# Two attentions in one kernel: when the value bank is emptied, and what TensorE does before the last group

### What is the reference?

```python
# first block
scores = einsum('bnqkgd,bnskd->bnkgqs', qb, kb) + bias          # 6 heads, windows of up to 3 blocks of 128 keys
p = exp(scores - m); p = p / (sum(p) + exp(sink_l - m))
out = einsum('bnkgqs,bnskd->bnqkgd', p, vb)
y = concatenate([y_ssm, y_fft, y_att]) @ w_out
x = x + gt_m * rms_norm(y, g_post_mix)
# second block: 8 heads with windows of up to 2 blocks, 8 heads causal with up to 8 blocks
mix = concatenate([out_a, out_b])
att = mix @ w_out_2 + b_out_2
h = h + rms_norm(att, attn_post_g)
```

### Which lines change?

Four edits, in the code that both attentions share:

1. ScalarE calls `y_part` at the front of its turn, ahead of the exponential of unit m+2 and of the high half of unit m, in place of behind them.
2. VectorE calls `y_sum` behind the masking of unit m+3 and ahead of the low half of unit m, in place of behind it.
3. The last group of each attention gathers its values in bank 7 in place of bank 6 (`bank`), and doesn't wait for `at_ad`.
4. `out_pe` is called from `att_pe`, in two parts: the tiles 0 and 1 of the first chunk come ahead of the last group's values, the rest behind them. The first part waits until VectorE has taken all scores (`at_s`), since these tiles write the banks 0 to 3. The waits for `at_yl` are set per chunk. `rows_chunk_pe` takes a list of tiles, and counts `w_used` only with tile 3.

```diff
-        def rows_chunk_pe(e, g, b, lhs, free, first, end, p):
+        def rows_chunk_pe(e, g, b, lhs, free, first, end, p, tiles=range(4)):
...
-            for i in range(4):
+            for i in tiles:
...
-            mm.then_inc(S("w_used"), 1)
+            if tiles[-1] == 3:
+                mm.then_inc(S("w_used"), 1)
...
-        def out_pe(e, p):
-            done = 6 if p == 0 else 22
-            if p == 0:
-                e.wait_ge(S("gl_l"), 6)
-                e.wait_ge(S("gl_h"), 6)
+        def out_pe(e, p, tiles):
+            done, scored = (6, 48) if p == 0 else (22, 176)
             for grp in range(2):
                 for m in range(4):
+                    if tiles[0] == 0 and (grp, m) != (0, 0):
+                        return
                     g = NG_G[p][grp] + m
-                    if m in (0, 3):
-                        e.wait_ge(S("at_yl"), done - 2 if m == 0 and grp == 0 else done - 1 + grp)
-                    rows_chunk_pe(e, g, g % NBUF, from_tiles(2 * m, grp),
-                                  ("n_tmp", p * 8) if grp else ("at_ad", [2 * done - 1, 2 * done - 1, 2 * done - 1, 2 * done]),
-                                  m == 0, m == 3, p)
+                    if p == 0 and (grp, m) == (0, 0):
+                        e.wait_ge(S("gl_l"), 6)
+                        e.wait_ge(S("gl_h"), 6)
+                    if p and grp == 0:
+                        e.wait_ge(S("at_yl"), (6 + 2 * (2 * m + 2), done - 1)[m == 3])
+                    elif m >= 2:
+                        e.wait_ge(S("at_yl"), (2, done - 1 + grp)[m == 3])
+                    first = (grp, m) == (0, 0)
+                    free = ("n_tmp", p * 8) if grp else ("at_s", [scored] * 4) if tiles[0] == 0 else \
+                        ("at_ad", [2 * done - 1, 2 * done - 1, 2 * done - 1, 2 * done])
+                    rows_chunk_pe(e, g, g % NBUF, from_tiles(2 * m, grp), free, m == 0, m == 3, p, tiles if first else range(4))
...
+            def bank(self, g):
+                return 6 if g + 1 < self.n // 4 else 7
...
-                    wait(e, S("at_ad"), g_ + g)
+                    if g + 1 < s.n // 4:
+                        wait(e, S("at_ad"), g_ + g)
...
-                    mm = e.matmul(PS[:, 6, c], a.v[d.v_ver % 2][:, k, :], x[:, k - kb0, c], start=i == 0, stop=i == len(todo) - 1,
+                    mm = e.matmul(PS[:, s.bank(g), c], a.v[d.v_ver % 2][:, k, :], x[:, k - kb0, c], start=i == 0, stop=i == len(todo) - 1,
...
+            out_pe(e, 3 if s.z else 0, range(2))
             values(s.n // 4 - 1, 0, 1)
+            out_pe(e, 3 if s.z else 0, range(2, 4))
...
                 g = m // 4
+                if m % 4 == 0 and m >= 8:
+                    y_part(g - 2)
                 if m + 2 < s.n:
                     exps(e, s, a, m + 2)
                 high(m)
-                if m % 4 == 0 and m >= 8:
-                    y_part(g - 2)
...
                     score(m + 3)
-                low_(m)
                 if m % 4 == 0 and m >= 8:
                     y_sum(m // 4 - 2)
+                low_(m)
...
```

More of the change, by code:

```diff
@@ L2419, in y_part @@
                 r, o = (slice(h * HD, (h + 1) * HD) for h in (d.half, 1 - d.half))
-                e.activation(a.t[g % 2][r], PS[o, 6, :], ACT.Copy).then_inc(S("at_yp"), 1)
+                e.activation(a.t[g % 2][r], PS[o, s.bank(g), :], ACT.Copy).then_inc(S("at_yp"), 1)
             def y_high(g):
@@ L2485, in y_sum @@
                 r = slice(d.half * HD, (d.half + 1) * HD)
-                e.tensor_tensor(a.t[g % 2][r], PS[r, 6, :], a.t[g % 2][r], ALU.add).then_inc(S("at_ad"), 1)
+                e.tensor_tensor(a.t[g % 2][r], PS[r, s.bank(g), :], a.t[g % 2][r], ALU.add).then_inc(S("at_ad"), 1)
             score(0)
@@ L2676, in _ @@
                 att_pe(e, att_bi, mem_bi)
-                out_pe(e, 0)
                 for f, p in ((0, 1), (1, 2)):
@@ L2682, in _ @@
                 att_pe(e, att_ab, mem_ab)
-                out_pe(e, 3)
                 up_pe(e, 2)
```

### What did one profiled run look like?

How to read it: one execution, slowest core, us unless ns; L and a number is a source line. 1 busy time by engine, 2 the same in 40 slices (tenths; PEclk the granted TensorE clock), 3 DMA queues, 4 the chain that set the end, 5 groups by cost and what they waited for, 6 DMA issues and landing times.

```text
span 3459.4 us, 41117 instructions
## 1 busy us (share of the span) xinstructions
PE 3214.1 (93%) x15279; PEld 2632.4 (76%) x15279; DVE 1821.0 (53%) x2645; ACT 1223.5 (35%) x2301; POOL 1760.5 (51%) x1335
## 2 busy tenths in 40 slices
PE   6978889799999999999999999979998999999987
PEld 3865578577777787788887888868876888887875
DVE  6779772888885125655541231177627555532133
ACT  3135372444442123443421230177614343412132
POOL 3331046655556576644565733353267554476652
PEclk8989999999999999999999999999999999999998
DMA  5534425322323432223335334546342233245232
GB/s 192 119 100 140 124 62 180 132 83 74 125 76 141 188 122 85 80 86 116 91 136 193 121 114 134 179 102 153 85 165 71 76 91 111 80 175 207 97 127 86
DMA packets 307714, 416.72 MB, mean 120 GB/s; under 512 B 59623, under 2 KB 231850, under 8 KB 306388
## 3 DMA queue, kind: packets, MB, share of 16 engines
q1 hardware_dynamic: 239768, 242.51, 23.8%
q10 hardware_dynamic: 62812, 154.67, 11.9%
q0 software_dynamic: 4960, 17.22, 1.5%
HBM read 326.88 MB, written 93.75 MB: 122 GB/s over the span
## 4 chain that ended last, share of the span: by engine, by line
PE 72%; DVE 14%; ACT 5%; issue 4%; DMA 2%; POOL 1%; ACTq 1%; SPq 0%; DVEq 0%; POOLq 0%
PE PS L900 63%; PE PS L2351 3%; PE PS L2367 2%; PE PS L2335 1%; DVE cset L1337 1%; DVE cset L1335 1%; DVE ss L1213 1%; DVE pt L769 1%; DMA w_raw<-ffn_w_down 1%; PE PS L836 1%; DVE h_lo L894 1%; DVE cset L1449 1%; ACT act L743 1%; ACT cset L1413 1%; DVE h_hi L892 1%
## 5 line engine op out<-in xcount | busy, mean ns | idle before, releaser
L1241 POOL TENSOR_TENSOR sl<-ss,sh 128x512 fp32r<-128x512 f32 x300 | 436.1, 1460 | 477.2 <-ACT sh L1228 476.0
L290 POOL TENSOR_TENSOR w_lo<-w_raw,w_hi 128x512 fp32r<-128x512 f32 x460 | 642.7, 1428 | 16.0
L286 POOL CAST w_hi<-w_raw 128x2048 fp32r<-128x2048 f32 x115 | 226.7, 1971 | 654.8 <-DMA w_raw<-w_in 199.5
L1449 DVE TENSOR_TENSOR cset<-cset,PS 128x512 f32<-128x512 f32 x360 | 236.2, 684 | 401.6 <-PE PS L900 354.2
L900 PE MATMUL PS<-h_hi,sh 128*128 128x512 f32 x960 | 378.0, 394 | 27.3 <-ACT cset L1387 25.4
L900 PE MATMUL PS<-h_hi,sl 128*128 128x512 f32 x960 | 375.7, 391 | 0.0
L900 PE MATMUL PS<-h_lo,sh 128*128 128x512 f32 x960 | 375.6, 391 | 0.0
L968 DVE TENSOR_TENSOR a_lo<-aT,a_hi 128x1024 fp32r<-128x1024 f32 x66 | 108.8, 1652 | 482.3 <-ACT a_hi L965 482.3
L1228 ACT ACTIVATE sh<-ss 128x512 fp32r<-128x512 f32 x285 | 179.9, 631 | 478.3 <-DVE ss L1213 478.2
L900 PE MATMUL PS<-w_hi,a_hi 128*128 128x512 f32 x1056 | 329.7, 394 | 20.5 <-POOL w_lo L290 14.7
L900 PE MATMUL PS<-w_lo,a_hi 128*128 128x512 f32 x1056 | 328.3, 392 | 0.0
(11 more groups left out here) (358 smaller groups left out, 6508.4 us busy)
## 6 DMA issues: line engine op xcount, KB each, us to landing
w_raw<-ffn_w_down SPq DMA_DIRECT2D x88, 512.0 KB, 4.3
sr<-ffn_w_gu SPq DMA_DIRECT2D x80, 512.0 KB, 5.2
ad<-cset ACTq DMA_DIRECT2D x66, 512.0 KB, 3.1
w_raw<-w_down SPq DMA_DIRECT2D x44, 512.0 KB, 4.3
xs<-px ACTq DMA_DIRECT2D x40, 512.0 KB, 2.8
sr<-w_up SPq DMA_DIRECT2D x40, 512.0 KB, 5.1
aT<-ad ACTq DMA_DIRECT2D x3, 5632.0 KB, 17.2
w_raw<-w_out SPq DMA_DIRECT2D x32, 512.0 KB, 4.5
```

The lines of the kernel that those rows point to most:

```text
L286: e.tensor_copy(w_hi[b][:, 0:n], w_raw[b][:, 0:n]).then_inc(S("w_hi"), 1)
L290: op = e.tensor_tensor(w_lo[b][:, s], w_raw[b][:, s], w_hi[b][:, s].bitcast(F32), ALU.subtract)
L1241: e.tensor_tensor(s.lo[p][:], src, s.hi[p][:].bitcast(F32), ALU.subtract).then_inc(S("s_op"), 1)
L1449: e.tensor_tensor(out, out, PS[:, b, :], op).then_inc(S("s_ev"), 1)
```

### How long did it take before?

| | |
|---|---|
| median of 3 runs | 3461.89 us (3457.28 to 3465.42) |
| the profiled execution's own time | 3461.22 us |
| its span in the profile | 3459.4 us |
| mean granted clock of TensorE | 0.969 |
| TensorE busy (matmuls) | 3214.1 us, 93% of the span |
| VectorE busy | 1821.0 us, 53% |
| ScalarE busy | 1223.5 us, 35% |
| GpSimd busy | 1760.5 us, 51% |
| first attention | about 426 to 512 us after the span's start |
| second attention | about 2249 to 2499 us |

### What was expected?

TensorE was taken to set the pace, in narrow stretches through a loop of all engines. Order -10.2, ends +1.2 and -0.9, clock +3.2 and -1.0 sum to -7.7 us: 3454.2 us from 3461.9, range 3442 to 3464.

### Did it help?

Run time went down by 0.6%.

The changed kernel's median is 3441.4 us (6 runs, 3434.67 to 3446.88) against 3462.91 us for the kernel before (6 runs, 3457.28 to 3466.95): ratio 0.994, 95% interval 0.9923 to 0.9956, so 21.5 us faster. The profiled execution took 3434.67 us, span 3432.8, clock 0.971.

What follows compares the result with a forecast made beforehand.

Steps and rivals of the forecast that it cites:

- The order, first attention: First attention, earlier copy and sum: 9 groups at 0.35 us plus one long wait at 0.9, 4.05 us gained.
- The order, narrow heads: Second attention's narrow heads, earlier copy and sum: 10 groups at 0.35 us plus three at 0.9, 6.2 us gained.
- The order, wide heads: Second attention's wide heads: the copy hides but low halves and transposes' banks come later; 0 us taken.
- The clock in the narrow heads: Second attention's narrow heads: fewer idle stretches bring back some clock; 1.0 us gained, bounds 0 and 3.
- The ends: Both attentions' ends: bank 7 and two tiles delay chunk 2; 1.2 us lost, 0.9 gained, plus 3.2 lost to clock.
- The clock term: Behind the two new 2.7 us waits before chunk 2: half clock, 1.6 us each, 3.2 us lost, bounds 0 and 3.2.
- (a): Attention ends: chunk 2 comes in time, no wait or slow stretch; -16.3 us in all, 3445.6 us; chance 0.12.
- (b): Attention loops: sum waits become diagonal waits, only the ends act; +3.5 us, 3465.4 us; chance 0.15.
- (c): Attention loops: all 22.4 us of value waits go; -19.9 us in all, 3442 us; chance 0.10.
- (d): Attention loops: exponential held behind the copy, transposes' bank late; 15.9 us lost with the ends, 3478 us; chance 0.06.
- the forecast's own case: Whole kernel: the terms as worked out, time between 3449 and 3459 us; chance 0.57.
- the 22.4 us that were its bound: All three attention stretches: TensorE's value matmuls wait 22.4 us for VectorE's sum, the most the new order can give.

Runs made afterwards that it cites:

- e1: Kernel before with only ScalarE's copy and VectorE's sum moved ahead in their turns; 3440.71 us, ratio 0.9947.
- e3: Changed kernel with SyncE's load of output chunk 2 started once its buffer is free; 3432.18 us, ratio 0.9914.
- e11: Changed kernel, bank 7 kept, but all output tiles behind the last group's values, timed in five runs; 3434.70 us, ratio 0.9921.
- e8: Changed kernel, bank 7 kept, but all output tiles behind the last group's values, one run; 3430.70 us.
- e10: Changed kernel again, without modification, timed beside later follow-ups; 3444.27 us, ratio 0.9945 to the kernel before.
- e4: Kernel before, unchanged, profiled once more to see how far stretches repeat; 3459.69 us.
- e5: Changed kernel with VectorE's old order: ScalarE's copy early, the sum still behind the low half; 3462.47 us.
- e6: Changed kernel with ScalarE's old order: VectorE's sum early, the copy still behind exponential and high half; 3480.38 us.
- e7: Changed kernel with the old order in ScalarE's and VectorE's queues from turn 72 on (wide heads); 3436.97 us.
- e2: Changed kernel with the old order in both queues, leaving only bank 7 and the two early output tiles; 3462.58 us, ratio 1.0003.
- e9: Kernel before, old order, with the first attention's values alternating between banks 6 and 3; 3462.47 us.
- e12: e3 with the old order in turns 72, 88, 104 and 120 of the wide heads alone; 3432.45 us, ratio 0.991.

### Why was the prediction right or wrong?

**The order, first attention: too low per group, near in the whole.** Forecast 4.05 us gained; measured 3.6 (e1), 3.9 (e3), 4.6 to 4.9 (e11, e8), 5.3 and 5.8 (e10, after). At full clock it is 32.4 - 29.5 = 2.9 us in five groups, 0.58 each, where the step gave 0.35 to nine of ten. Part of what is lower in the whole, in e1, e3 and e11, is a third group at a clock of 0.76 to 0.80.

**The order, narrow heads: the term that failed.** Forecast 10 x 0.35 + 3 x 0.9 = 6.2 us; measured 94.5 - 82.3 = 12.2 us (e4 against e10), of which 1.2 are clock, so 11 us. Four groups in a row took 5.66, 6.28, 5.60 and 5.77 us before and 5.02, 5.18, 4.78 and 5.02 after: 0.64, 1.10, 0.82 and 0.75 gained. The 0.9 for the three long waits was near. What failed is the 0.35 for the other ten, taken over from one group of the first attention. In the kernel before, five of these ten waits are 0.84 to 0.92 us long, and in the narrow heads copy and sum find idle time that the model group didn't have. The group with the long wait at 2304.71 and the same one after:

```profile
2302.76 0.66 PE L2351 MATMUL PS<-dg_ab,pr_ab 128*128 128x128 f32 x4
2302.84 0.38 ACT L2411 ACTIVATE ph_ab<-PS 128x256 fp32r<-128x256 f32 x1 [0.87 <-PE PS L2351]
2303.25 0.59 ACT L2420 ACTIVATE t_ab<-PS 64x512 f32<-64x512 f32 x1
2303.87 0.69 DVE L2486 TENSOR_TENSOR t_ab<-PS,t_ab 64x512 f32<-64x512 f32 x1 [0.19 <-ACT t_ab L2420]
2304.85 0.60 POOL L2523 TENSOR_SCALAR dg_ab<-ident,ast 128x128 f32<-128x128 f32 x1 [2.23 <-DVE ast L2480]
...
2287.94 0.59 ACT L2432 ACTIVATE t_ab<-PS 64x512 f32<-64x512 f32 x1
2288.93 0.69 DVE L2498 TENSOR_TENSOR t_ab<-PS,t_ab 64x512 f32<-64x512 f32 x1
2289.20 0.71 PE L2360 MATMUL PS<-dg_ab,pr_ab 128*128 128x128 f32 x4
2290.25 0.60 POOL L2535 TENSOR_SCALAR dg_ab<-ident,ast 128x128 f32<-128x128 f32 x1 [1.11 <-DVE ast L2492]
```

Before, the copy and the sum start after the turned product, and the reciprocal that GpSimd's diagonal waits for comes behind them: 2.09 us from the product to the diagonal. After, the copy is done and the sum begun before the product starts, and it takes 1.05 us. So they left the way to the diagonal, and it comes 1.0 us sooner. In the first attention the copy started only at 497.73, next to the product, and 0.49 us came of it. The diagonal did become the next late thing, but of the 11.1 us of waits only 2.3 came back there, not half. That the idle time is the reason in every narrow group is read from two of them; e5 and e6 show that both queues are needed.

**The order, wide heads: wrong, 0 taken, 3.1 us measured.** That the banks of the transposes come free later is right (4.4 us of new waits), in place of the 3.7 us that went. By TensorE's waits the stretch should not have changed; by e7 the order made 2.6 of the 3.1 us. Which instructions carry the 0.5 us of each odd group stays open.

**The clock in the narrow heads: right in kind, low in size.** Forecast 1.0 us gained, bounds 0 and 3. The group at 6.98 in place of 5.77 us was 1.2 us, and it is at 5.03 after; but it is slow in the first trace only. The last narrow group was slow by as much in every trace of the old order and is not in the new. That makes 2.4 us between the two profiled executions and 1.2 between e4 and e10. Both kernels keep the lower clock of the first groups (windows of their first 11.8 us have 0.57).

**The ends: the total right, partly by luck.** The path was as given: the first low half ends 3.55 us after the values, and the split 15.9 us later (15.56 forecast). The second took 16.4 us, since the load was 0.9 longer. Waits 3.05 and 3.55 us, forecast 2.7 twice; to chunk 2 +1.6 and 0.0 us, forecast +1.2 and -0.9. The clock term was 3.2 us, for half clock behind both waits; the rows behind the first stayed at full clock, so it was 0.1 + 1.7 = 1.9. The ends cost 3.5 us, as forecast, because 1.3 us too little on the way to chunk 2 and 1.3 too much for the clock cancel. e11 shows that without the tiles they would have given 3.3. e2 has the ends alone; they cost 4.5 us in its trace, its median says 1.6 us, and its interval, to 1.0013, holds up to 4.5.

**The sum.** -10.2 became -3.6 to -5.8, -11 and -3.1, which is -18 to -20, with -1.2 to -2.4 of clock and about +3.5 of ends: -15 to -19 us. The medians differ by 21.5, and by 18.7 in the set with e10. The remainder lies in stretches that the change doesn't touch and that spread between executions.

**The rivals.** (a) fell: chunk 2 came late at both ends. (b) fell for the order, yet is exactly what e9 does. (c) hit the total within 0.6 us, but its 22.4 us did not go: a part came back as waits for the diagonal, and the wide heads gave some that it didn't count. (d) did not happen in the change; e6, at 3480.38 us, shows that a loss of this size was near, by VectorE standing in front of the copy and not by the bank. The direction was called with a chance of 0.53 only, and rightly; the forecast's own case, 3449 to 3459, with 0.57, did not come. The median is 0.6 us past the range, less than the stretches that the change doesn't touch differ by between executions, so that it ended just past the bound and not within it says nothing. The order stayed inside the 22.4 us that were its bound, though in the wide heads the named waits were no bound: 3.1 us were gained while TensorE's waits for sum, diagonal and bank went from 8.1 to 8.6.

**Versions that beat both.** e3 (0.9914), e12 (0.991) and e11 (0.9921), against 0.994 and 0.9945 for the changed kernel; the intervals touch those of the changed kernel, and the stretches of the ends (6 to 8 us) bear them out. The simplest of them is the early load.

### What carries over to other kernels?

When a loop runs through four engines, work out a reordering over two of its turns, with everything queued behind the moved instruction, and test it in both queues together: half of this one gave nothing or cost 13 us in its stretches, both together gained 20. Look for where the moved work finds idle time, group by group: here a price taken from one group was less than half of what the others gave. A second bank removes the name of a wait, and the time only if nothing else in the loop is as late. Before work is pulled ahead into an idle gap, follow what the delayed work releases; here 24 matmuls set ahead of a gap of 1.5 us delayed a load by more than its slack, and starting that load when its buffer is free was worth twice what the gap was.

### What did the runs show that I had not expected?

After waits of like length the clock did not always fall. Behind the first attention, waits of 2.46 to 2.87 us were followed by 23.3 to 23.5 us for two chunks in e2, e5 and e6 (half the clock for a time, against 21.76 with no wait), but waits of 2.48 to 3.05 us by 21.9 in e7, e10 and the changed kernel. The windows right behind the two waits of e2 show it:

```profile
539.80:543.10 3.30, 3.27 (x8) 2.62 (x9) 0.00 (x0) 0.00 (x0) 3.15 (x3) 0.50 1.03 411
2525.20:2528.50 3.30, 3.29 (x10) 2.64 (x11) 0.00 (x0) 0.00 (x0) 3.15 (x3) 0.67 1.03 410
```

At the first end the clock is 0.50 in e2 and 1.00 in the changed kernel, though the latter had waited longer; the three that fell have the longer first attentions (85.88 to 89.08 us against 79.45 to 79.95), so TensorE was less busy before. That is a coincidence in six runs and not tested. Behind the second attention a wait of 3.29 us (e7) left the clock alone and waits of 3.31 to 3.59 in the other five did not.

And the load of chunk 2 was not of one length. Behind the first attention GpSimd waited 8.25 to 8.84 us for it. Behind the second it waited 9.15 to 9.47 us in the six kernels that have the two tiles and start the load late, and 8.36 to 8.81 in the six without the tiles. So the 0.9 us that the second end was off by goes with the tiles; what lengthens the load was not looked into.
